# Samples' memory attention in column groups of 32, values as the passing operand

## What was changed

Scores: the full-width product of each sample is replaced by one of 32 columns, the quarter of the tile that holds the sample's 16 rows and those of its neighbour (for which the queries are zero). Samples 2g and 2g+1 add up in column group g, and the loop goes through the four groups innermost.

Values: probabilities are now the loaded operand, 32 columns of them that begin at the sample's 16, and the sample's values (128 memory tokens x 256 channels) are the one that passes. The outcome has rows on partitions: sample 4 half + g stands in partitions 32g to 32g+15 of half `half`; the 16 rows behind them are another sample's probabilities times these values and are not read. (For the last sample of m=0 they run on into the next 128 columns; for m=1 into what lies behind them in the buffer.) ScalarE copies this 128x512 tile to SBUF, TensorE transposes it in four parts, and VectorE reads the parts that it needs.

```diff
--- before.py
+++ after.py
@@ -1270,6 +1270,8 @@
             s_in, s_s, s_m, s_x, s_p, s_t, s_e, s_o, s_k, s_kt, s_kk, s_z, s_d = (
                 sem(f"mem{l}_{m}") for m in ("cache_in", "scores", "max", "exp", "probs", "turned", "turned_kept", "out", "merged",
                                              "keys_turned", "keys_kept", "queries", "dve"))
+            s_oc, s_ot = sem(f"mem{l}_out_rows"), sem(f"mem{l}_out_turned")
+            o_rows = pr[(NC_P + 1) % 2][:, 0:512]
             scale = MHD ** -0.5
             with nc.Block() as block:
                 @block.sync
@@ -1292,10 +1294,10 @@
                                 ins = TE.matmul(pp[c % 2][:, h * MEM:(h + 1) * MEM], qmT[64 * j:64 * j + 64, a, c * P:(c + 1) * P],
                                                 mem_kT[64 * j:64 * j + 64, l, a, :], start=True, stop=True)
                         else:
-                            for b in range(DB):
-                                for a in range(2):
-                                    ins = TE.matmul(pp[c % 2][:, 0:MEM], Zq[:, a, b * P:(b + 1) * P], KT[:, a, b, :],
-                                                    start=(b == 0 and a == 0), stop=(b == DB - 1 and a == 1))
+                            for n, (i, a) in enumerate(itertools.product(range(2), range(2))):
+                                for g in range(DB // 2):
+                                    b, w = 2 * g + i, slice(32 * g, 32 * g + 32)
+                                    ins = TE.matmul(pp[c % 2][w, 0:MEM], Zq[:, a, b * P:(b + 1) * P][:, w], KT[:, a, b, :], start=(n == 0), stop=(n == 3))
                         ins.then_inc(s_s, 1)
 
                     def turn(c):
@@ -1319,13 +1321,22 @@
                                     ins = TE.matmul(pp[3][:, h * P:(h + 1) * P], mem_v[:, l, m, (h % 2) * P:(h % 2 + 1) * P],
                                                     prT[:, 2 * h + m, :], start=(m == 0), stop=(m == 1))
                         else:
-                            for a in range(2):
-                                for b in range(DB):
-                                    for m in range(2):
-                                        o = (a * DB + b) * MH * DS
-                                        ins = TE.matmul(pp[3][:, o:o + MH * DS], mvc[:, b, m, a * P:(a + 1) * P],
-                                                        prT[:, m, b * MH * DS:(b + 1) * MH * DS], start=(m == 0), stop=(m == 1))
+                            two = prT.rearrange("p k t -> p (k t)")
+                            for half in range(2):
+                                for m in range(2):
+                                    for g in range(4):
+                                        b = 4 * half + g
+                                        at = m * P + b * MH * DS
+                                        ins = TE.matmul(pp[3][32 * g:32 * g + 32, half * MEM:(half + 1) * MEM], two[:, at:at + 32], mvc[:, b, m, :],
+                                                        start=(m == 0), stop=(m == 1))
                         ins.then_inc(s_o, 1)
+
+                    def turn_out():
+
+                        pe.wait_ge(s_oc, 1)
+                        for k in range(4):
+                            ins = TE.transpose(pp[2][:, k * P:(k + 1) * P], o_rows[:, k * P:(k + 1) * P], ident)
+                        ins.then_inc(s_ot, 1)
 
                     def keys():
 
@@ -1352,6 +1363,7 @@
                         if c + 2 == NC_P:
                             keys()
                             scores(c + 2)
+                    turn_out()
 
                 @block.scalar
                 def _(act):
@@ -1381,6 +1393,8 @@
                                 act.activation(KT[:, :, 2 * n:2 * n + 2, :], pp[2 + n % 2][:].rearrange("p (a b m) -> p a b m", a=2, b=2), ACT.Copy).then_inc(s_kk, 1)
                         if c + 1 == NC_P:
                             exp(c + 1)
+                    act.wait_ge(s_o, NCH)
+                    act.activation(o_rows, pp[3][:, 0:512], ACT.Copy).then_inc(s_oc, 1)
 
                 @block.vector
                 def _(dve):
@@ -1394,7 +1408,7 @@
                         dve.sem_inc(s_m, 1)
 
                     def merged(c):
-                        dve.wait_ge(s_o, c + 1)
+                        dve.wait_ge(*((s_o, c + 1) if c < NC_P else (s_ot, 1)))
                         for j in range(2):
                             k = slice(64 * j, 64 * j + 64)
                             if c < NC_P:
@@ -1404,8 +1418,9 @@
                                     ins.then_inc(s_k, 1)
                             else:
                                 for a in range(2):
-                                    src = pp[3][k, a * P:(a + 1) * P].rearrange("p (b h t) -> p b h t", b=DB, h=MH)[:, :, 2 * a + j, :]
-                                    V.tensor_copy(mergedT[k, 6 + a, SEQ:T].rearrange("p (b t) -> p b t", b=DB), src)
+                                    h = 2 * a + j
+                                    src = pp[2][k, 0:512].rearrange("p (f a g w) -> p a f g w", f=2, a=2, g=4)[:, a, :, :, h * DS:(h + 1) * DS]
+                                    V.tensor_copy(mergedT[k, 6 + a, SEQ:T].rearrange("p (f g t) -> p f g t", f=2, g=4), src)
 
                     d(V.memset(Zq, 0.0))
                     for a in range(2):
```

## What the kernel has to compute

```python
D_MODEL, SEQ, DEPTH = 1024, 512, 2
DEC_BATCH, DEC_SEQ = 8, 4
MEM_TOKENS, MEM_HEADS, MEM_HD = 256, 4, 64

def memory_attention(q, mk, mv):       # q (8,4,4,64); mk, mv (8,256,4,64) for the samples
    s = jnp.einsum('blhd,bmhd->bhlm', q, mk, preferred_element_type=F32) * MEM_HD ** -0.5
    p = jax.nn.softmax(s, axis=-1).astype(mv.dtype)
    return jnp.einsum('bhlm,bmhd->blhd', p, mv)

def deltanet_mixer(...):               # layer 0; mla_mixer of layer 1 ends in the same way
    ...
    mo = memory_attention(qm.reshape(B, L, MEM_HEADS, MEM_HD), mem_k, mem_v)
    merged = jnp.concatenate([o.reshape(B, L, DN_V_W).astype(u.dtype), mo.reshape(B, L, MEM_W)], axis=-1)
    return merged @ w_out, new_buf, s_new.astype(s0.dtype)
```

## The kernel as it stood

| | us |
|---|---|
| median of 3 executions | 1827.52 (1817.89 to 2290.08) |
| profiled execution, its own time | 1826.46 |
| its span in the profile | 1824.5 |
| TensorE matmul busy (PE) | 1518.0 (83%) |
| TensorE weight load busy (PEld) | 1041.9 (57%) |
| VectorE busy (DVE) | 619.0 (34%) |
| ScalarE busy (ACT) | 374.2 (21%) |
| mean granted TensorE clock | 0.895 of full speed |

### Profiler output for the unedited kernel

One profiled execution on the slowest core, in us unless ns is written; L12 is line 12 of the kernel. 1 busy time (PEld: TensorE's weight loads), 2 busy tenths in 40 slices (PEclk: granted clock), 3 DMA queues, 4 the chain that ended last, 5 costly groups with the idle time before them and its releaser, 6 DMA issues. The chain is left out here.

```text
span 1824.5 us, 23103 instructions
## 1 busy us (share of the span) xinstructions
PE 1518.0 (83%) x9161; PEld 1041.9 (57%) x9161; DVE 619.0 (34%) x1373; ACT 374.2 (21%) x975; POOL 227.6 (12%) x224
## 2 busy tenths in 40 slices
PE   6999896899777986988893599999978968988880
PEld 3788665799666545544451376566657445544440
DVE  3354304565354124121111524455522042221114
ACT  2234103344214010101000111323422010100011
POOL 0000003111240001222212000101100002222212
PEclk9999996899877897998997699999978987999995
DMA  9611350000432524999993400403440545999964
GB/s 314 158 70 70 100 115 1 1 1 1 137 104 92 216 86 180 378 385 388 398 409 124 181 20 18 173 1 116 174 157 28 207 187 209 381 402 395 394 276 162
DMA packets 105491, 328.90 MB, mean 180 GB/s; under 512 B 19030, under 2 KB 59838, under 8 KB 79232
## 3 DMA queue, kind: packets, MB, share of 16 engines
q1 hardware_dynamic: 89106, 275.42, 41.1%
q0 software_dynamic: 15040, 47.74, 7.4%
q10 hardware_dynamic: 1248, 4.46, 0.6%
HBM read 301.46 MB, written 41.84 MB: 188 GB/s over the span
## 5 line engine op out<-in xcount | busy, mean ns | idle before, releaser
L1758 PE MATMUL pp<-ring,uT 128*64 128x256 f32 x2048 | 278.2, 415 | 54.8 <-issue 44.6
L1758 PEld LDWEIGHTS pp<-ring,uT 128*64 128x64 f32 x2048 | 148.3, 142 | 173.1 <-issue 97.6
L553 PE MATMUL pp<-uT,ring 128*128 128x272 f32 x576 | 136.8, 396 | 0.9 <-PEq L353 0.9
L1778 PE MATMUL pp<-ring,uT 128*64 128x512 f32 x512 | 122.0, 598 | 1.2 <-ACT uT L1808 1.2
L553 PEld LDWEIGHTS pp<-uT,ring 128*128 128x128 f32 x576 | 109.1, 192 | 22.8 <-issue 1.0
L1460 PE MATMUL pp<-ring,uT 128*128 128x512 f32 x256 | 115.5, 615 | 4.0 <-PEq L132 4.0
L1796 DVE COPY uT<-pp 128x128 f32<-128x128 f32 x64 | 18.6, 291 | 246.2 <-PE pp L1768 246.2
L1873 POOL DMA_INDIRECT expert_rows<-uT,row_of_slot x64 | 64.5, 1008 | 268.9 <-ACT uT L1808 268.9
L1802 ACT ACTIVATE uT<-pp 128x128 f32<-128x128 f32 x64 | 17.7, 277 | 388.0 <-PE pp L1758 388.0
L1460 PEld LDWEIGHTS pp<-ring,uT 128*128 128x128 f32 x256 | 50.4, 198 | 67.6 <-issue 67.6
L1868 POOL DMA_INDIRECT scaled_rows<-normed_rows,token_of_slot x64 | 61.0, 953 | 170.3 <-PE pp L1746 134.5
(11 more groups left out here) (578 smaller groups left out, 2501.4 us busy)
## 6 DMA issues: line engine op xcount, KB each, us to landing
ring<-in_w_exp_gate SPq DMA_DIRECT2D x64, 1024.0 KB, 23.6
ring<-in_w_exp_up SPq DMA_DIRECT2D x64, 1024.0 KB, 29.4
ring<-in_w_exp_down SPq DMA_DIRECT2D x64, 1024.0 KB, 28.2
ring<-in_w_in_a SPq DMA_DIRECT2D x4, 3072.0 KB, 12.1
expert_rows<-zero_rows SPq DMA_DIRECT2D x4, 2048.0 KB
expert_rows<-zero_rows SPq DMA_DIRECT2D x4, 1088.0 KB
x<-in_x_prompt SPq DMA_DIRECT2D x2, 2048.0 KB, 11.1
ring<-in_w_out_a SPq DMA_DIRECT2D x2, 2048.0 KB, 14.2
```

The costliest lines, as they stand in the source:

```text
L553: TE.matmul(pp[n % 2][:, at], w[:, j, ct * P:(ct + 1) * P], uT[:, j, t], start=(j == 0), stop=(j == DJ - 1))
L1758: ins = TE.matmul(pp[0][q * SLOTS:(q + 1) * SLOTS, b * 512:b * 512 + 2 * P], xT[b][:, j, :], w[:, :, j, q, :], start=(j == 0), stop=(j == ...
L1778: ins = TE.matmul(pp[2][q * SLOTS:(q + 1) * SLOTS, 0:512], hT[b][:, j, :], w[:, j, q * 512:(q + 1) * 512], start=(j == 0), stop=(j == 1))
```

## A guess before measuring

TensorE was taken to bound both layers' memory-attention stage ends; scores save 5.1 us and values 7.0 us a layer, 24 us in all, from about 1824 us to 1801 us, between 1790 and 1815 us.

## On the chip

The edit saved 1.4% of the run time.

The changed kernel takes 1800.39 us in the median of four executions (1798.42 to 1803.36), the kernel before 1826.09 us: ratio 0.9861, 95% interval 0.9835 to 0.9887, a gain of 25.7 us. The median of before holds one execution of 2290.08 us, which the ratio, which goes by fast executions, leaves out; the median of the other three is 1824.66 us. Its profiled execution takes 1799.43 us with a span of 1797.5 us, 27.0 us under the span before.

The account below looks back on a forecast made before the run.

Parts of the forecast that it names:

- That TensorE bounds both places: At the ends of both layers' memory-attention stages other engines wait for TensorE; VectorE sits idle 12.66 and 12.36 us.
- That four groups overlap fully: Samples' scores: 32 records at 55 to 65 ns each, 2.1 us instead of 7.2, saving 5.1 us a layer.
- The rival: Column groups run one after another at 0.219 us a record; scores save nothing, values 2 us a layer: 1820 us.
- What the values cost before: Samples' values fall from 64 records to 32 of the same kind: 2.1 us instead of 11.1 on average.
- The new work behind the values: ScalarE copy 0.60 us, way back to TensorE about 0.4, four transposes 1.04: 2.0 us a layer added.
- That what follows simply moves ahead: Work behind the memory-attention stage, expert weights included, is issued when the stage has ended and simply starts earlier.
- The way to a slower kernel: Serial groups plus a granted clock 1 to 1.5% lower in the expert stages behind: about 1848 us.

## Looking back

### Why the prediction was right

The prediction was 1801 us, within 1790 to 1815; 1800.39 us were measured, 25.7 us under the kernel before (ratio 0.9861, interval 0.9835 to 0.9887). That the two agree to 0.6 us is luck: the forecast took off 24 us from 1824, the measurement 25.7 from 1826.09, and the executions of either kernel spread over about 5 us or more. The main cause is that products of 32 loaded columns in four different column groups of TensorE run at the same time, and that they replace slower forms on the path that sets the end: the samples' scores fell from 7.17 to 1.93 us in each layer, their values from 12.17 and 10.06 us to 1.93 us. With 1.4 us a layer of new work behind the values, the stretch from the scores to the next stage became 25.8 us shorter over both layers. An estimate splits this. Four spans of 32 records at the whole array's pace, 7.17 us each, against 1.93 us make 21 us for the products that run at the same time; 7.6 us are a lower clock during the old form of the values (below); 2.8 us of new work go off. No run had the values turned around without the groups. With the scores alone changed the kernel took 1812.31 us (ratio 0.994), with the values alone 1809.35 us (0.9912): the two parts add up within their intervals.

**That TensorE bounds both places** held. The other engines waited for it before (VectorE 12.7 and 12.4 us), and its savings came through one for one.

**That four groups overlap fully**, read from two groups of 160 columns that ran 65 ns a record, held: 55 to 65 ns a record were forecast, 2.1 us a span, and 1.93 us were measured, 0.216 us for each four records or 54 ns a record. The 2.1 us go by the lower bound; 65 ns would have given 2.4 us. The kernel before held a closer row, products of 32 columns in four groups with 256 columns passing, at 57 ns a record (3.66 us over 64):

```profile
670.26 3.66 PE L201 MATMUL pp<-ring,uT 128*32 128x256 f32 x64
```

With the same products in another order, those of one group behind one another, the four spans took 4.6 us each and the kernel 1807.9 us (0.9925 of the kernel before, against 0.9861). Records of one group started 0.216 us apart, as whole-array records of 256 columns do, so a load of a quarter of the columns alone saves nothing here; those of four groups start 7 ns apart. The rival, groups one after another with 1820 us for the kernel, is ruled out. The Trainium skill, page "TensorEngine Tiling (Array Packing)", section "Theoretical Speedup", gives up to 4x where the small dimension is at most 32; here 7.17 to 1.93 us is 3.7x for the scores.

**What the values cost before** was read rightly and understood in part. The forecast took their 11.1 us mean as the price of 64 records. In fact the granted clock fell from 2.4 to 1.2 GHz 1.8 us into this span in layer 0 and 4.1 us into it in layer 1, though weight loads filled every us. With 64 columns passing in each product instead of 16, and no other change in TensorE's work, the clock stayed at 2.4 GHz during the span, which fell to 7.33 us in both layers (kernel 1818.91 us, ratio 0.9958). Of the 22.2 us before, 14.7 were therefore 64 records at 0.11 us, and 7.6 were the lower clock. The sum came out right because the change also removes these products: all of its own stretch runs at 1.00. The forecast did not foresee this, so that part of its hit is luck. The Trainium skill, page "TensorE: Matmul & The Clock Gate", section "What's actually happening", says that the gate knows 1.2 and 2.4 GHz and follows how busy the array has been. The two levels are those of this trace. But a TensorE that the profile calls busy did not keep the upper one: in the kernel before, matmul and weight load both stood at 1.00 of the us in which the clock fell.

**The new work behind the values was oversized.** Forecast were 2.0 us a layer: the copy of 0.60, 0.4 for the way back and 1.04 for the transposes. The copy was right (0.60). TensorE started 0.05 us after its end, and not 0.4: the forecast had taken the 0.4 us from a place in layer 1 (ScalarE's end at 1401.42 to TensorE's start at 1401.83) where TensorE's row names a VectorE copy as what it waited for, and that copy ended only at 1401.69. The four transposes took 0.66 us: they are four records, since a transpose leaves one record in this trace and not two as a product does, and the eight records of 1.04 us were eight transposes. From the last value product to VectorE's copies 1.4 us passed. That is 0.6 us a layer in the kernel's favour.

**That what follows simply moves ahead** missed a little. In layer 1 the output projection had inherited the low clock: these are its first microseconds, before and then after the change (busy and count of PE, PEld, VectorE, ScalarE and GpSimd, then granted clock, DMA share, GB/s).

```profile
1413.70:1416.00 2.30, 2.27 (x3) 1.17 (x4) 0.06 (x1) 0.00 (x0) 0.00 (x0) 0.50 0.55 121
1416.00:1420.00 4.00, 4.00 (x6) 1.54 (x5) 0.00 (x0) 0.00 (x0) 0.00 (x0) 0.55 0.99 416
```

```profile
1390.30:1392.60 2.30, 2.29 (x6) 1.10 (x7) 0.06 (x1) 0.00 (x0) 0.00 (x0) 1.00 0.51 135
1392.60:1396.60 4.00, 4.00 (x11) 1.83 (x10) 0.00 (x0) 0.00 (x0) 0.00 (x0) 1.00 1.02 422
```

These rows, again before and after, have the projection's products (least, median and longest duration in ns, then the first start in layer 0 and the last in layer 1):

```profile
L1460 PE MATMUL pp<-ring,uT x256: 592/592/1193, 612.9 to 1471.2; 128*128 128x512 f32 x128
```

```profile
L1475 PE MATMUL pp<-ring,uT x256: 592/592/1061, 599.9 to 1444.9; 128*128 128x512 f32 x128
```

From its first record in layer 1 to its last the projection took 1413.7 to 1471.2, 57.5 us, before and 1390.3 to 1444.9, 54.6 us, after. These 2.9 us come on top of the 25.8. In layer 0 its first 3.1 us ran at a mean clock of 0.68 after the change, at 0.50 before, so there little was gained; the changed kernel is not free of the low clock just behind its stretch. All other differences between the two spans are of one or a few us with either sign (the time up to the scores of layer 0 is 1.0 us longer after the change), and none is put down to it.

**The way to a slower kernel**, serial groups with a lower clock behind them, did not occur: the four groups ran at the same time, and the mean granted clock of the whole kernel went from 0.895 to 0.901.

### What to carry to other kernels

When a step multiplies many small independent blocks with TensorE, give each a column group of its own and let the loop over groups be the innermost: the same 16 products took 1.93 us in that order and 4.6 us with the groups outermost. Look at the granted clock of a stretch and not only at its busy time before you price it: a long run of products with 16 passing columns was busy all the time and lost the clock 1.8 and 4.1 us after its start, for itself and for the stage behind it. Turning such a product around, so that the small operand is loaded and the wide one passes, costs a copy and a few transposes, here 1.4 us against 8 to 10 saved, of which 5.4 do not depend on the clock (7.33 to 1.93 us).

### What the runs showed of the hardware that was not expected

- More work can take less time: 64 passing columns instead of 16 took the values from 12.17 and 10.06 us to 7.33 us, as the clock stayed at 2.4 GHz during them. In layer 0 it fell soon behind them instead: the next stage's first 3.2 us ran at 0.50. At 2.4 GHz a record with a load of 128 columns came every 0.112 us, with 64 columns passing or with 16; at 1.2 GHz one with 16 came every 0.213 us.
- Two column groups overlap to a depth of some four records where one ends and the next begins. This made the order with groups outermost, 4.6 us, faster than the 5.7 to 7.0 us that were expected of it. Which record belongs to which group is inferred from the order of the program.
- Going from 32-column products back to whole-array transposes left the weight load idle for 0.41 us, named as issue, where the kernel before had no such gap; the transposes took 1.09 us instead of 1.04. The Trainium skill, page "TensorEngine Tiling (Array Packing)", section "Key Properties", says that a change of tiling mode drains TensorE; the trace agrees: the load waited until 589.15, just ahead of the last product's end at 589.22, where in the kernel before it followed the last load at once.
